# A third weight slot for the key and value projection, its first loads issued earlier, background casts and w_out loads placed elsewhere

### Which function is being tuned?

```python
hn = _rmsnorm(h, norm_mix_g[l])
proj = hn @ w_in[l]                                     # 4384 columns
pool_out = _pool_mixer(proj[..., :POOL_WIDTH], ...)     # windowed means, small map
rwkv_out = _rwkv7_mixer(proj[..., POOL_WIDTH:], ...)    # sequential state, 16 heads
mixed = jnp.concatenate([pool_out, rwkv_out], axis=-1)
h = h + mixed @ w_out[l]
mem_n = _rmsnorm(mem, norm_mem_g[l])                    # 256 memory tokens
kv = (mem_n @ w_kv).reshape(B, M, 2, XATTN_HEADS, XATTN_HEAD_DIM)   # 2048 x 4096 weight
h = h + _memory_xattn(hn, mem_n, w_q[l], w_kv[l], w_o[l])
h = h + _hier_moe(hn, ..., w_gate[l], w_up[l], w_down[l])
```

### Which lines change?

A third slot is laid over buffers of the pooling group and the later `Vp` tiles of heads 2 and 3 (whose order in memory changes for that); blocks 0 to 23 rotate through three slots, blocks 24 to 31 through two. Block 0 is issued when the last pooling group starts, block 1 after the last input block is summed, block 2 at the start of the stage. Background casts are issued at every third round up to round 257 in place of every fourth up to round 329. The seven w_out chunks 4 to 10 are issued together with chunks 0 to 3, when the last value block is transposed, and no longer at round 311.

```diff
-        o.cast = 1 if 0 <= r < NR * NI + 10 and r % 4 == 0 else 0
+        o.cast = 1 if 0 <= r < 258 and r % 3 == 0 else 0
         o.w_first = kv and f == len(STEPS)
         kv = f < len(STEPS)
         o.mixed = r == 2 * NR * 4 * 7 + 17
-        o.w_more = r == 2 * NR * 31 + 1
+        o.w_more = o.w_first
...
-        vp_at = [low + 6144 + i * 256 for i in range(7)] + [G_OFF]
-        Vp = [[big[:, vp_at[mc * 4 + h]:vp_at[mc * 4 + h] + 256].bitcast(BF16) for h in range(4)] for mc in range(2)]
+        vp_at = [G_OFF] + [low + 6144 + i * 256 for i in range(7)]
+        Vp = [[big[:, vp_at[h * 2 + mc]:vp_at[h * 2 + mc] + 256].bitcast(BF16) for h in range(4)] for mc in range(2)]
+        kvs = [wbs[2], wbs[1], r3(big[:, vp_at[4]:vp_at[4] + 1024].bitcast(BF16), 16)]
...
+        def kv_slot(b):
+            return b % 3 if b < 24 else b % 2
...
-                    m = mm(pb[:, 0:256], wbs[2 - b % 2][:, kc, :], memT[kc // 8][:, kc % 8, :], kc == 0, kc == KC - 1)
+                    m = mm(pb[:, 0:256], kvs[kv_slot(b)][:, kc, :], memT[kc // 8][:, kc % 8, :], kc == 0, kc == KC - 1)
...
+        def pool_kv(b):
+            pool.e.dma_start(out=kvs[kv_slot(b)], in_=w_kv[b * 128:(b + 1) * 128, :].rearrange("p (k n) -> p k n", k=16)).then_inc(*land("kvw", b, slot=kv_slot(b)))
...
             b = SUMMED_KV.get(f)
-            if b is not None and b + 2 < 32:
+            if b is not None and b != 23 and b < 30:
                 pool.wait_ge(*at("p_kv", b))
-                pool.e.dma_start(out=wbs[2 - b % 2], in_=w_kv[(b + 2) * 128:(b + 3) * 128, :].rearrange("p (k n) -> p k n", k=16)).then_inc(*land("kvw", b + 2, slot=b % 2))
+                pool_kv(b + 3 if b < 23 else b + 2)
...
                     if gi > 0:
                         pool.wait_ge(*at("p_mix", gi - 1, 3, 1))
+                    if gi == 3:
+                        pool.wait_ge(*at("p_in", LAST_OF_LOAD[32]))
+                        pool_kv(0)
...
+            if g == LAST_IN:
+                pool.wait_ge(*at("p_in", LAST_IN))
+                pool_kv(1)
             if STEPS[f][0] == "kv0":
-                pool.wait_ge(*at("p_in", LAST_IN))
-                for b in range(2):
-                    pool.e.dma_start(out=wbs[2 - b % 2], in_=w_kv[b * 128:(b + 1) * 128, :].rearrange("p (k n) -> p k n", k=16)).then_inc(*land("kvw", b, slot=b % 2))
+                pool.wait_ge(*at("p_mix", 3, 3, 1))
+                pool.wait_ge(*at("pooled", 3, 3, 1))
+                pool_kv(2)
```

### What does the profiler show before the change?

The page is one execution under the profiler, slowest core; times in us unless marked ns, Lnnn a source line. Parts: engine busy times, 40 slices in busy tenths (PEclk is TensorE's granted clock), DMA queues, the critical chain, the costliest instruction groups (busy, mean ns, idle before and its releaser), DMA issues.

```text
span 3238.3 us, 74173 instructions; the slowest of 8 cores (3197.2 to 3238.3 us)
## 1 busy us (share of the span) xinstructions
PE 2750.9 (85%) x28068; PEld 1482.8 (46%) x28068; DVE 1487.7 (46%) x2482; ACT 1339.8 (41%) x2623; POOL 915.1 (28%) x1099
## 2 busy tenths in 40 slices
PE   2878999998998997665998899999996588899886
PEld 2434555544544544443444355455654244444443
DVE  5415666665656674331444233322324544444445
ACT  4424566555555554331222122222222144455544
POOL 0011231132224262120000011000001366666665
PEclk9989999999999998885999899998997799999998
DMA  8587555646664537797799799979997787988883
GB/s 235 119 131 115 114 94 117 113 89 104 115 113 89 109 76 128 128 188 145 182 206 192 171 111 111 167 181 180 191 182 133 245 249 239 254 267 254 251 228 107
DMA packets 153533, 519.86 MB, mean 161 GB/s; under 512 B 41538, under 2 KB 58562, under 8 KB 129122
## 3 DMA queue, kind: packets, MB, share of 16 engines
q0 software_dynamic: 85888, 329.77, 54.0%
q1 hardware_dynamic: 62690, 151.81, 18.0%
q10 hardware_dynamic: 4608, 33.56, 2.9%
HBM read 709.85 MB, written 294.13 MB: 310 GB/s over the span
## 4 chain that ended last, share of the span: by engine, by line
PE 64%; DMA 17%; issue 7%; DVE 5%; POOL 3%; ACT 3%; another core or an unknown queue 0%; SPq 0%; DVEq 0%; ACTq 0%; POOLq 0%
PE bk L476 64%; DMA big<-w_kv 5%; DMA big<-wub,big 4%; DMA big<-h_s 3%; DMA rkv_s<-big 2%; DMA big<-wqb 1%; DMA big<-x 1%; DVE big L1778 1%; POOL big L2222 1%; POOL big L2102 1%; DMA h_s<-big 1%; POOL big L2230 0%; DVE big L1431 0%; POOL h_s L2249 0%; DVE big L1694 0%
## 5 line engine op out<-in xcount | busy, mean ns | idle before, releaser
L476 PE MATMUL bk<-big 64*64 64x64 bf16 (+7 forms) x28068 | 2750.9, 268 | 466.5 <-DMA big<-w_kv 86.5
L476 PEld LDWEIGHTS bk<-big 64*64 64x64 bf16 (+3 forms) x28068 | 1482.8, 113 | 1734.1 <-issue 908.8
L1235 ACT ACTIVATE big<-big 128x512 bf16<-128x512 f32 x128 | 80.6, 630 | 395.6 <-DVE big L1636 391.3
L1551 DVE TENSOR_TENSOR big<-bk,big 128x256 bf16<-128x256 f32 x256 | 108.2, 423 | 274.2 <-PE bk L476 270.9
L1636 DVE TENSOR_TENSOR big<-bk,big 128x512 f32<-128x512 f32 x128 | 84.8, 688 | 296.2 <-PE bk L476 248.4
L1356 ACT ACTIVATE big<-bk 128x512 bf16<-128x512 f32 x96 | 57.3, 597 | 354.6 <-PE bk L476 338.3
L1997 DVE CAST big<-bk 128x512 bf16<-128x512 f32 x96 | 66.1, 689 | 252.3 <-PE bk L476 228.6
L1166 ACT ACTIVATE big<-bk 128x512 bf16<-128x512 f32 x192 | 114.4, 596 | 161.7 <-PE bk L476 160.1
L1379 ACT ACTIVATE big<-bk,big 128x512 f32<-128x512 f32 x192 | 131.6, 688 | 42.3 <-PE bk L476 37.6
L1461 DVE SCALAR_TENSOR_TENSOR big<-bk,big 128x512 f32<-128x512 f32 (+1 forms) x108 | 80.8, 748 | 142.3 <-ACT big L1061 84.4
L2015 DVE SCALAR_TENSOR_TENSOR big<-big 128x2048 f32<-128x2048 f32 x48 | 114.1, 2378 | 51.8 <-POOL big L2257 51.8
(11 more groups left out here) (171 smaller groups left out, 2394.8 us busy)
## 6 DMA issues: line engine op xcount, KB each, us to landing
big<-x SPq DMA_DIRECT2D x32, 1024.0 KB, 11.6
wgb<-wg_l POOLq DMA_DIRECT2D x64, 512.0 KB, 18.8
wub<-wu_l POOLq DMA_DIRECT2D x64, 512.0 KB, 18.3
wdb<-wd_l POOLq DMA_DIRECT2D x64, 512.0 KB, 18.0
h_s<-big ACTq DMA_DIRECT2D x32, 1024.0 KB, 16.2
rkv_s<-big SPq DMA_DIRECT2D x96, 256.0 KB, 6.0
big<-rkv_s SPq DMA_DIRECT2D x96, 256.0 KB, 6.1
big<-w_in POOLq DMA_DIRECT2D x34, 512.0 KB, 10.4
```

The costliest lines, as they stand in the source:

```text
L476: return pe.e.matmul(o, lhsT=lhsT, rhs=rhs, start=start, stop=stop)
L1551: dve.e.tensor_tensor(out=Wn[:, :, 64:128], in0=r3(bank("p_lb", i, n)[:, 0:256], 4), in1=Wc[:, :, 64:128], op=ALU.add).then_inc(*tick("wp" ...
```

### What were the times without the change?

| | us |
|---|---|
| median of 3 runs | 3423.01 |
| lowest and highest run | 3270.72, 3443.83 |
| profiled execution, its own time | 3240.58 |
| its span (core 4, the slowest) | 3238.3 |
| spans of the eight cores | 3197.2 to 3238.3 |
| TensorE busy | 2750.9 (85%) |
| VectorE, ScalarE, GpSimd busy | 1487.7, 1339.8, 915.1 |
| mean granted TensorE clock, core 4 | 0.921 |

### Did it help?

Run time went down by 1.3%.

| | before | after |
|---|---|---|
| median of all runs, us | 3372.55 (10 runs) | 3204.26 (10 runs) |
| lowest and highest, us | 3232.19, 3465.22 | 3183.46, 3227.34 |
| ratio of undisturbed runs | | 0.9866 (0.981 to 0.9921) |
| span of the profiled execution | 3238.3 (core 4) | 3202.3 (core 2) |
| mean span of the eight cores | 3214.4 | 3170.9 |

The kernel became 1.3% faster. The lowest run of before is 3232 us, and 1.3% of that is about 43 us.

A forecast was written before the change was run, and what follows sets the result against it. The prediction took the key and value stage's rounds to be bound by waits for w_kv weights. 65 + 15 - 5 = 75 us less than 3423 gave 3348 us, range 3170 to 3380 us.

The forecast's parts named there:

- 86.5 us of wait go, but for 22 us of jitter and the last blocks in two slots: Key and value stage, about 1221 to 1489 us: most of TensorE's 86.5 us idle for w_kv goes, 65 us less.
- a higher clock gives 15 us in the stage and in the last rounds: Key and value stage (clock 0.80) and last rounds (0.54): less idling raises the clock, an estimated 15 us less.
- eleven w_out chunks at the end and 21 more casts in the earlier rounds cost 5 us together: Before the output projection and in earlier rounds (DMA share 0.47): late chunks and added casts give back 5 us.

### Why was the prediction right in the stage and wrong ahead of it?

The prediction gave 75 us less on a time before of 3423 us; measured was a ratio of 0.9866, about 43 us. The direction held. The size did not: the gain was little over half of what was forecast, and over 2% faster, held the likeliest at 0.55, did not come true. That the measured median (3204 us) lay in the range was luck, for the range had been made wide for the spread of the runs before, and the median was 144 us below the 3348 us predicted.

**The cause of the gain** is that TensorE no longer waits for w_kv weights. That wait fell from 85.4 to 9.1 us (mean over the cores), and the stretch from the first key block (the start of the stage) to the end of the rounds from 278.9 to 192.8 us. Two parts of the change did it in about equal shares. With the cast schedule alone, the stretch fell to 235.4 us and the wait to 54.4 us; with the third slot, the early blocks and the late w_out chunks but the old casts, to 235.6 us and 26.7 us (from 276.3 and 83.8 us, all on cores 4 to 7). There the wait fell by 57 us and the stretch by only 41 us, because TensorE waited 12 us more for VectorE and stood idle 11 us more without a releaser that the profile shows, which is more than the 9 us of busy time that a higher clock saved. Each alone made the kernel 0.7 to 0.8% faster (0.993 and 0.9921), and the product, 0.985, is what both together gave within the interval.

**Step: 86.5 us of wait go, but for 22 us of jitter and the last blocks in two slots.** Right, and a little cautious: 9 us stayed. The landing of a block fell from 9.0 to 7.0 us at the median with the casts out of the queue; with the third slot and the old casts it was 9.7 us (8.8 us before, on the same four cores). The landing of 28.4 us behind the seven w_out chunks went too. That it was those chunks is read from the trace (they were issued just ahead of that load, and with the casts gone a load behind them still took 22.0 us); moving them alone was not tried.

**Step: a higher clock gives 15 us in the stage and in the last rounds.** Right in the stage, though the 15 us had no working. The granted clock there rose from 0.78 to 0.90 (mean over the cores), and TensorE's busy time for the same 3020 matmuls or so fell from 173.1 to 153.6 us, in a second pair of profiles from 174.4 to 155.7 us: 19 us. What the step left out is that half to two thirds of this went to other idling: idle time without a shown releaser rose in the same stretch from 6.9 to 16.1 us and from 5.3 to 17.6 us. So the stretch fell by only 10 us more than the wait did in the first pair, and by 2 us more in the second. The last rounds without fill gave nothing of note. Between the same two marks, mean over the cores, they took 32.1 us before and 31.1 us after, at a clock of 0.65 and 0.67; the 0.54 of the one window before was that of one core. The stretch from the first key block to the end of the rounds on core 5, first pair of profiles, before and after (length, busy PE, PEld, DVE, ACT, POOL, granted clock, DMA share, GB/s), and the two waits that matter in it:

```profile
1235.90:1511.40 275.50, 175.46 (x3016) 124.16 (x3016) 88.79 (x201) 94.42 (x239) 47.98 (x74) 0.77 0.82 145
...
PE bk L476 <- DMA big<-w_kv: 79.8, 19, 21.9
...
PE bk L476 <- issue: 4.7, 2, 3.3
```
```profile
1273.50:1468.50 195.00, 154.16 (x3024) 110.67 (x3017) 88.85 (x201) 93.38 (x239) 40.25 (x59) 0.90 0.84 157
...
PE bk L480 <- issue: 12.3, 9, 2.5
PE bk L480 <- DMA big<-w_kv: 11.5, 5, 2.9
```

**Step: eleven w_out chunks at the end and 21 more casts in the earlier rounds cost 5 us together.** This is the step that failed. The chunks cost nothing that can be seen: TensorE waited for them 1.6 us before and 1.4 us after, mean over the cores. The casts are what the 34 to 41 us ahead of the stage go to: the first key block came at 1272.9 us and not 1231.5 us, and in a second pair of profiles on one chip at 1286.6 and not 1252.7 us. The kernel before with nothing but the new schedule had it at 1275.2 us, and the changed kernel with casts at every fourth round at 1249.6 us. With the same number of issues on GpSimd, but 64 KB read in place of 1 MB for each cast after the 32nd job, it came at 1214.3 us (called the small casts below). So the bytes cost, and not the issues; the new waits and early loads cost a few us at most. The prediction had argued from a DMA share of 0.47 that there was room. That was the mean of one window of 100 us; between 300 and 900 us the share was 0.57 already and rose to 0.67. Nor did a share of 0.57 mean that there was room, for 4.0% fewer matmuls were done in that window.

**How the bytes reach TensorE.** It isn't by a wait for weights or rows: those waits did not grow. Waits of TensorE between 300 and 1150 us on core 5 (us in total, times, longest), second profile of before, then second profile of after:

```profile
PE bk L476 <- issue: 36.8, 30, 3.0
PE bk L476 <- DVE big L1599: 7.2, 6, 2.0
```
```profile
PE bk L480 <- issue: 59.1, 39, 4.7
PE bk L480 <- DVE big L1603: 5.2, 5, 1.6
```

"issue" is idle time for which the profile shows no releaser. Mean over the cores it was 18.8 us with the small casts, 34 and 45 us in the two profiles of before, 58 and 64 us in those of after, 60 us with the new schedule alone, and 44 us in both variants of the changed kernel with casts at every fourth round. Some 20 us of the loss are here. A part of the rest can be the clock, which in the same stretch was 0.974 and 0.968 in the two profiles of before, 0.961 and 0.956 in those of after. The DMA queues of core 5 between 300 and 900 us, kernel after, show one that no line of the program issues (packets, MB, share):

```profile
q0 software_dynamic: 9056, 37.82, 42.4%
q1 hardware_dynamic: 18720, 30.02, 21.7%
q8 instruction: 79, 1.29, 1.0%
```

1.29 MB in 79 packets is 16.3 KB a packet, and TensorE's sequencer ran 20371 instructions in this window, 258 for each packet. The Trainium skill, "Runtime: NRT & Kernel Launch", section "Instruction fetch mechanics", says that a sequencer fetches its instructions over a DMA queue of its own in blocks of 16 KiB and that the cost is mostly hidden. The packet size agrees.

The traces tie the idle time to this queue. Between 300 and 1150 us the eight profiles (two of each kernel, one of each variant, eight cores each) hold 1286 pauses of TensorE longer than 0.6 us for which no releaser is shown. If the sequencer's instructions (weight loads, matmuls, semaphore waits) are numbered from the start of the program, the number of the instruction that follows the pause, modulo 256, is 188, 189 or 190 in 1285 of the 1286, on every core and in every kernel. Of the 1095 pauses as long that do have a releaser, only 15 lie within three of that place. And 1238 of the 1286 end between 1 and 2 us after a 16 KB packet of q8 has been moved, where 13% of random moments would. So these pauses are TensorE waiting for its next block of instructions. They hold 13 us a core with the small casts, 28 and 38 us in the two profiles of before, and 50 and 56 us in those of after, that is most of the idle time without a releaser. "Mostly hidden" agrees by count: some 110 to 119 blocks come in that stretch, and 8.5 of them caused such a pause with the small casts, 16 and 19 before, 25 and 29 after. The rest is not hidden, and it grows with the bytes that the casts move.

The Trainium skill, "DMA: Bandwidth & Descriptors", section "Issuing engines are not separate DMA queues", says that all transfers run on the same 16 engines and interleave, which would make a block of instructions wait behind casts. The packet of a block itself took 1.0 to 1.1 us at the median in all eight profiles, with the small casts (1.04 us) as with the full ones (1.01 us), so a late block started late. That it started late because casts were ahead of it is argued, since no trace shows what the fetch waits for before it starts.

**A choice that the prediction did not price: where else the casts could go.** With 65 casts in the rounds in place of 86, the rounds ended 20 us earlier, but the other 21 fell to the end of the cast queue, where the experts' first rows wait for it: TensorE waited 61.6 us in one piece and not 7.9 us, and from the end of the rounds to the end of the kernel it took 1775 us and not 1705 us. A cast costs some 3.3 us there. In the rounds, 66 casts after job 32 cost 1272.9 - 1214.3 = 58.6 us, 0.9 us each; by the two pairs of profiles the 21 that the change adds ahead of the stage cost 1.6 to 2.0 us each. Either way it is the cheaper place: the variant with fewer casts in the rounds took about 0.994 of the time before, the full change 0.9866.

### What carries over to other kernels?

Background transfers have a price at every place where they can stand: price the place they are moved to with the same care as the one they leave, by the number of matmuls in an equal window at two densities, and not by the mean DMA share. To open a stage that waits for weights, give it another slot and empty its queue: the two together took 89% of the wait here, the empty queue alone 36% and the slot (with early first blocks and late w_out chunks) alone 69%. Where an effect of 1% is split into stages, take two profiles of each kernel, since one execution can lie 20 us off at a mark that the theories dispute.

### What did the runs show that I had not expected?

TensorE's idle time without a shown releaser is not a constant of the program: between 300 and 1150 us it ran from 18.8 to 64 us in kernels with the same matmuls in those rounds, and it followed the bytes that the casts moved. In a program of some 59,000 TensorE instructions, waiting for instructions is a cost of its own, and its mark is that the pauses lie a multiple of 256 instructions apart. It shows in the key and value stage as well: in the two profiles of each kernel all 162 pauses over 0.6 us without a releaser lie at that same place, about 2 to a core before (6 and 4 us a core) and 8 to a core after (15 and 16 us). That the waits for weights had covered them before is likely, but not shown. The mean span of the cores fell by more than that of the slowest core did in the second pair of kernels on one chip: 3253.4 to 3198.9 us is 1.7%, while the ratio of the times was 0.9881 (0.9835 to 0.9928).
